# Gram columns before the norm lengths, two query lengths moved, and sums of squares with the head matrix as stationary

**Trace summary.** How to read it: one execution, slowest core, us unless ns; L and a number is a source line. 1 busy time by engine, 2 the same in 40 slices (tenths; PEclk the granted TensorE clock), 3 DMA queues, 4 the chain that set the end, 5 groups by cost and what they waited for, 6 DMA issues and landing times.

```text
span 1360.4 us, 16684 instructions
## 1 busy us (share of the span) xinstructions
PE 1254.3 (92%) x6360; PEld 631.2 (46%) x6360; DVE 499.4 (37%) x1173; ACT 244.2 (18%) x471; POOL 193.4 (14%) x178
## 2 busy tenths in 40 slices
PE   5999998998899888897999999999997999998994
PEld 3444473644445655565455543434333343433441
DVE  4069694223364666666144452221211211111100
ACT  4000033123203333443111111000000000000000
POOL 2000002522200000000000002021221222121121
PEclk9999998899999889999999999999999999999998
DMA  7010110010011011030552266999999999999992
GB/s 273 0 63 0 62 46 17 1 64 6 8 73 45 7 38 36 5 129 1 208 217 108 87 265 234 424 402 406 405 408 410 415 403 399 392 391 415 414 377 44
DMA packets 52477, 261.83 MB, mean 192 GB/s; under 512 B 22771, under 2 KB 23043, under 8 KB 40108
## 3 DMA queue, kind: packets, MB, share of 16 engines
q1 hardware_dynamic: 42684, 243.74, 44.2%
q0 software_dynamic: 9520, 16.82, 5.1%
q10 hardware_dynamic: 192, 0.18, 0.1%
HBM read 245.96 MB, written 29.93 MB: 203 GB/s over the span
## 4 chain that ended last, share of the span: by engine, by line
PE 61%; DMA 16%; issue 8%; DVE 7%; POOL 4%; DVEq 2%; ACT 1%; SPq 0%; POOLq 0%; ACTq 0%
PE ps L1260 23%; PE ps L964 10%; DMA arena<-in_ex_down 8%; PE ps L1154 8%; PE ps L968 4%; DMA out<-arena 3%; PE ps L1095 3%; PE ps L1126 2%; DMA arena<-h_rows,arena 2%; POOL arena L2211 2%; DMA arena<-in_ex_gate 2%; PE ps L1111 1%; DVE arena L1643 1%; PE ps L1247 1%; POOL arena L2207 1%
## 5 line engine op out<-in xcount | busy, mean ns | idle before, releaser
L1260 PE MATMUL ps<-arena 128*32 128x512 f32 (+2 forms) x2496 | 489.6, 597 | 18.9 <-DMA arena<-in_ex_down 7.7
L1260 PEld LDWEIGHTS ps<-arena 128*32 128x32 f32 (+2 forms) x2496 | 172.3, 131 | 296.0 <-issue 291.6
L968 PE MATMUL ps<-arena 128*128 128x512 f32 x384 | 173.7, 605 | 0.0
L964 PE MATMUL ps<-arena 128*128 128x512 f32 x320 | 137.6, 592 | 0.0
L1804 DVE TENSOR_TENSOR arena<-arena,ps 128x512 f32<-128x512 f32 x23 | 15.8, 689 | 274.2 <-PE ps L1260 274.0
L2300 POOL DMA_INDIRECT out<-arena x38 | 60.7, 1598 | 380.5 <-DMA out<-arena 215.7
L1154 PE MATMUL ps<-arena 128*128 128x512 f32 x256 | 113.3, 595 | 0.8 <-DVE arena L1680 0.8
L968 PEld LDWEIGHTS ps<-arena 128*128 128x128 f32 x384 | 72.6, 195 | 83.1 <-issue 81.5
L964 PEld LDWEIGHTS ps<-arena 128*128 128x128 f32 x320 | 60.7, 190 | 76.7 <-issue 76.7
L1810 DVE TENSOR_SCALAR arena<-ps,arena 128x1024 f32<-128x1024 f32 x23 | 29.5, 1284 | 150.5 <-PE ps L1260 146.4
L1154 PEld LDWEIGHTS ps<-arena 128*128 128x128 f32 x256 | 47.8, 190 | 54.9 <-issue 53.6
(11 more groups left out here) (314 smaller groups left out, 1153.2 us busy)
## 6 DMA issues: line engine op xcount, KB each, us to landing
arena<-in_ex_gate SPq DMA_DIRECT2D x32, 2048.0 KB, 23.9
arena<-in_ex_up SPq DMA_DIRECT2D x32, 2048.0 KB, 21.2
arena<-in_ex_down SPq DMA_DIRECT2D x32, 2048.0 KB, 24.7
arena<-in_w_in SPq DMA_DIRECT2D x5, 2048.0 KB, 8.1
arena<-in_x SPq DMA_DIRECT2D x16, 512.0 KB, 6.1
arena<-bias_by_distance SPq DMA_DIRECT2D x4, 1024.0 KB, 5.7
arena<-in_w_out SPq DMA_DIRECT2D x8, 512.0 KB, 6.9
out<-arena SPq DMA_DIRECT2D x8, 512.0 KB, 2.7
```

Source lines behind the costliest of these rows:

```text
L964: last = mm(ps[:, bank, :], w[:, k, col:col + P], hT[:, k, m * 512:(m + 1) * 512], **f)
L968: last = mm(ps[:, bank, :], hT[:, k, m * P:(m + 1) * P], w[:, k, 0:512], **f)
L1260: last = mm(ps[r0:r1, to, :], rowsT[:, k, r0:r1], weights[buf][:, k, cols], start=(k == 0), stop=(k == n_k - 1))
```

**Old kernel.**

| what | value |
|---|---|
| time, median of 3 runs | 1365.24 us (1364.95 to 1366.78) |
| the profiled execution | 1362.34 us, span 1360.4 us |
| PE / DVE / ACT / POOL busy in the span | 1254.3 / 499.4 / 244.2 / 193.4 us |
| PE busy, 204 to 238 us | 28.67 of 34 us, mean granted clock 0.90 |
| PE busy, 238 to 272 us | 33.88 of 34 us, mean granted clock 0.82 |
| PE busy, 306 to 340 us | 30.55 of 34 us, mean granted clock 1.00 |
| granted clock 212 to 220, 220 to 224, 224 to 228 us | 0.71, 0.72, 1.00 |
| granted clock 256 to 264, 264 to 272, 272 to 276 us | 0.73, 0.50, 0.82 |
| DMA rate in the last 15 of 40 slices but the very last | 377 to 424 GB/s |

**Reference program.**

```python
h = _rms_norm(x, norm_mix[layer])
proj = h @ w_in[layer]
dq, dk, dv, dz, da, db, aq, ak, av, cu = jnp.split(proj, offsets, axis=-1)
# gated DeltaNet: short convolution, silu, then per head of 64
qkv = jax.nn.silu(_causal_depthwise_conv(jnp.concatenate([q, k, v], axis=-1), conv_w))
q = _l2norm(q) * (DN_HEAD_DIM ** -0.5)      # x * rsqrt(sum(x * x) + EPS)
k = _l2norm(k)
g = -jnp.exp(a_log) * jax.nn.softplus(a + dt_bias)
G = jnp.cumsum(g, axis=-1)                   # inside each chunk
a_mat = jnp.where(strict, jnp.einsum('bhnid,bhnjd->bhnij', kb, k) * decay, 0.0)
# attention: per head of 64
q = _rms_norm(heads(q), q_norm) * (AT_HEAD_DIM ** -0.5)
k = _rms_norm(heads(k), k_norm)
```

**Patch.** The diff does five things. The reduction and the division for the first two query tiles move up in VectorE's order, among the last operations of the convolution branch. The squares of the DeltaNet's queries and keys move from GpSimd to VectorE. Their sums over the heads are made with a 32-column head matrix as the stationary operand, into four groups of 32 partitions, with 512 moving columns; VectorE copies these 128x1024 sums to SBUF and TensorE turns them with eight transposes. The sums of g over the chunks become a step of their own, two projection steps earlier. And `chunk_columns` of a tile comes before the length and division of the query or key tile, not behind them.

```diff
--- before.py
+++ after.py
@@ -908,18 +908,29 @@
                     last = tr(ps[:, 4 + j % 2, c * P:(c + 1) * P], stage[:, j % 2, c * P:(c + 1) * P], ident)
                 last.then_inc(qk_turned, 1)
 
-            def sums_of_squares():
+            def gate_sums():
 
                 pe.wait_ge(gate_v, 2)
                 pe.wait_ge(cv_varsb, 1)
                 mm(ps[:, 6, 0:32], tri, g_col, start=True, stop=True)
-                mm(ps[:, 6, 32:64], ones, g_col, start=True, stop=True)
+                mm(ps[:, 6, 32:64], ones, g_col, start=True, stop=True).then_inc(sums_mm, 1)
+
+            def sums_of_squares():
+
+                pe.wait_ge(gate_v, 3)
                 pe.wait_ge(dn_squared, 4)
-                heads = bd[:, 0:P:HD]
+                heads = bd[:, 0:P:4]
+                for half in range(2):
+                    for c in range(4):
+                        last = mm(ps[32 * c:32 * c + 32, 6 + half, :], heads, dn_sq[:, c, half * 512:(half + 1) * 512],
+                                  start=True, stop=True)
+                last.then_inc(sums_mm, 1)
+
+            def turn_sums():
+
+                pe.wait_ge(gate_v, 4)
                 for t in range(TILES):
-                    for c in range(4):
-                        at = 64 + (c // 2) * 32 + 4 * t + 2 * (c % 2)
-                        last = mm(ps[:, 6, at:at + 2], dn_sq[:, c, t * P:(t + 1) * P], heads, start=True, stop=True)
+                    last = tr(ps[:, 6 + t // 4, (t % 4) * P:(t % 4 + 1) * P], junk[:, t * P:(t + 1) * P], ident)
                 last.then_inc(sums_mm, 1)
 
             def chunk_decay(t):
@@ -927,7 +938,7 @@
                 if t:
                     pe.wait_ge(chunk_v, 2 * t)
                 else:
-                    pe.wait_ge(gate_v, 3)
+                    pe.wait_ge(gate_v, 5)
                     pe.wait_ge(dn_silu, 6)
                 for h in range(4):
                     mm(ps[:, 7, h * P:(h + 1) * P], g_col[:, 4 * t + h:4 * t + h + 1].to_broadcast([P, P]), tri,
@@ -990,8 +1001,12 @@
                     last.then_inc(cv_var, 1)
                 if n > FIRST_QK and n - FIRST_QK - 1 < 16:
                     turn_qk(n - FIRST_QK - 1)
+                if n == FIRST_QK + 4:
+                    gate_sums()
+                if n == FIRST_QK + 5:
+                    sums_of_squares()
                 if n == FIRST_QK + 6:
-                    sums_of_squares()
+                    turn_sums()
 
 
             D0, D1, D2, PV, TB = 0, 1, 2, 3, 4
@@ -1447,12 +1462,33 @@
             nc.vector.reciprocal(junk, junk).then_inc(cv_varsb, 1)
             for c in range(2, 6):
                 dn_conv(c)
+
+            def lengths_of(j):
+
+                v.wait_ge(qk_sq, j + 1)
+                nc.vector.tensor_reduce(ss2[:, j % 2, :], sqb.rearrange("p (h d) -> p h d", d=HD), AX.X, ALU.add)
+                nc.vector.drain()
+                if j < 8:
+                    ts(ss2[:, j % 2, :], ss2[:, j % 2, :], HD * EPS, None, ALU.add).then_inc(qk_ss, 1)
+                else:
+                    ts(ss2[:, j % 2, :], ss2[:, j % 2, :], 1.0 / HD, EPS, ALU.mult, ALU.add).then_inc(qk_ss, 1)
+
+            def divided(j):
+
+                v.wait_ge(qk_rs, j + 1)
+                s3 = stage[:, j % 2, :].rearrange("p (h d) -> p h d", d=HD)
+                tt(s3, s3, bc_h(rs2[:, j % 2, :]), ALU.mult).then_inc(qk_normed, 1)
+
+            lengths_of(0)
             v.wait_ge(cv_rstd, 1)
             tt(yc, yc, bc_f(junk, 2), ALU.mult).then_inc(cv_normed, 1)
+            divided(0)
+            lengths_of(1)
 
             v.wait_ge(act_took, 4 + 8 + 4 + 8)
             tt(zg.rearrange("p t (h d) -> p (t h) d", d=HD), zg.rearrange("p t (h d) -> p (t h) d", d=HD),
                bc_f(par[:, P_ON:P_ON + HD], TILES * DN_HEADS), ALU.mult).then_inc(zg_done, 1)
+            divided(1)
 
             a8 = ab[:, :, 0:4]
             b8 = ab[:, :, 4:8]
@@ -1491,6 +1527,12 @@
                 tt(of_bank(at_out_b[:, t % 2]), ps[:, 6:8, 0:256].rearrange("p b (c n) -> p b c n", c=2), of_bank(decay[:, t]),
                    ALU.mult).then_inc(chunk_v, 1)
 
+            def squared(chunks):
+
+                for c in chunks:
+                    v.wait_ge(dn_silu, (3, 4, 1, 2)[c])
+                    tt(dn_sq[:, c, :], dconv[:, c, :], dconv[:, c, :], ALU.mult).then_inc(dn_squared, 1)
+
             for j in range(16):
                 if j == 3:
                     v.wait_ge(gate_a, 2)
@@ -1499,12 +1541,11 @@
                     nc.vector.drain()
                     stt(g3, t13, -1.0, bc_f(ea, TILES), ALU.mult, ALU.mult)
                     nc.vector.drain().then_inc(gate_v, 1)
-                if j == 7:
+                    squared((2, 3))
+                if j == 4:
                     v.wait_ge(sums_mm, 1)
                     nc.vector.tensor_copy(Gc, ps[:, 6, 0:32])
                     nc.vector.tensor_copy(Gtot, ps[:, 6, 32:64])
-                    ts(q_eps, ps[:, 6, 64:96], EPS, EPS * HD, ALU.add, ALU.mult)
-                    ts(k_len, ps[:, 6, 96:128], EPS, None, ALU.add)
                     nc.vector.drain().then_inc(gate_v, 1)
                 if j == 8:
                     v.wait_ge(gate_a, 3)
@@ -1516,18 +1557,24 @@
                     nc.vector.drain().then_inc(gate_v, 1)
                 if 9 <= j:
                     chunk_scaled(j - 9)
-                v.wait_ge(qk_sq, j + 1)
-                nc.vector.tensor_reduce(ss2[:, j % 2, :], sqb.rearrange("p (h d) -> p h d", d=HD), AX.X, ALU.add)
-                nc.vector.drain()
-                if j < 8:
-                    ts(ss2[:, j % 2, :], ss2[:, j % 2, :], HD * EPS, None, ALU.add).then_inc(qk_ss, 1)
-                else:
-                    ts(ss2[:, j % 2, :], ss2[:, j % 2, :], 1.0 / HD, EPS, ALU.mult, ALU.add).then_inc(qk_ss, 1)
-                v.wait_ge(qk_rs, j + 1)
-                s3 = stage[:, j % 2, :].rearrange("p (h d) -> p h d", d=HD)
-                tt(s3, s3, bc_h(rs2[:, j % 2, :]), ALU.mult).then_inc(qk_normed, 1)
-                if 9 <= j:
                     chunk_columns(j - 9)
+                if j >= 2:
+                    lengths_of(j)
+                    if j == 5:
+                        v.wait_ge(sums_mm, 2)
+                        nc.vector.tensor_copy(junk.rearrange("p (b n) -> p b n", b=2), ps[:, 6:8, :])
+                        nc.vector.drain().then_inc(gate_v, 1)
+                    if j == 6:
+                        v.wait_ge(sums_mm, 3)
+                        for half in range(2):
+                            sums = ps[:, 6 + half, :].rearrange("p (t m s) -> p t m s", t=4, s=16)[:, :, :, 0]
+                            here = slice(16 * half, 16 * half + 16)
+                            ts(q_eps[:, here].rearrange("p (t h) -> p t h", t=4), sums[:, :, 0:4], EPS, EPS * HD, ALU.add, ALU.mult)
+                            ts(k_len[:, here].rearrange("p (t h) -> p t h", t=4), sums[:, :, 4:8], EPS, None, ALU.add)
+                        nc.vector.drain().then_inc(gate_v, 1)
+                    divided(j)
+                    if j == 3:
+                        squared((0, 1))
             chunk_scaled(TILES - 1)
             chunk_columns(TILES - 1)
 
@@ -2035,10 +2082,10 @@
                     f(t2, t2, ACT.Ln, bias=1.0)
                     f(t4, t4, ACT.Ln, bias=1.0).then_inc(gate_a, 1)
                 if n == FIRST_QK + 7:
-                    act.wait_ge(gate_v, 3)
+                    act.wait_ge(gate_v, 5)
                     f(lnk, k_len, ACT.Ln).then_inc(gate_a, 1)
                 if n == FIRST_QK + 8:
-                    act.wait_ge(gate_v, 4)
+                    act.wait_ge(gate_v, 6)
                     f(eG, Gc, ACT.Exp)
                     f(ekd, ekd, ACT.Exp)
                     f(k_len, lnk, ACT.Exp, scale=0.5)
@@ -2209,10 +2256,6 @@
                 if j >= 2:
                     pool.wait_ge(qk_normed, j - 1)
                 tt(rs2[:, j % 2, :], ss2[:, j % 2, :], half_neg, ALU.pow).then_inc(qk_rs, 1)
-                if j in (3, 4):
-                    for n, c in enumerate(((2, 3), (0, 1))[j - 3]):
-                        pool.wait_ge(dn_silu, 2 * (j - 3) + n + 1)
-                        tt(dn_sq[:, c, :], dconv[:, c, :], dconv[:, c, :], ALU.mult).then_inc(dn_squared, 1)
 
             for n in range(2):
                 pool.wait_ge(blocks_out[n], 64 * TILES // 2)
```

**Forecast.** TensorE was taken to bound the kernel from 205 to 371 us. Savings of 5.8, 10.9 and 8.1 us summed to 24.8 us, carried whole to the end: 1340.5 us predicted, between 1335 and 1349.

**After the run.** The edit saved 1.6% of the run time.

| | before | after |
|---|---|---|
| time, median | 1365.1 us (1362.9 to 1366.78, 4 runs) | 1341.48 us (1341.22 to 1344.14, 4 runs) |
| profiled execution | 1362.34 us, span 1360.4 us | 1341.66 us, span 1339.8 us |
| last record of the projection starts | 421.4 us | 393.9 us |
| from there to the first record of the output projection | 230.6 us | 236.4 us |
| from there to the end of the span | 708.4 us | 709.5 us |

The kernel became 23.6 us faster: ratio 0.9844, interval 0.9805 to 0.9884. In the two profiles the projection ends 27.5 us earlier, and 5.8 + 1.1 us are given back behind it. So the profiled executions differ by 20.7 us and the medians by 23.6: the profiled execution of the kernel before, 1362.34 us, was shorter than its four runs in the table.

A forecast was written before the change was run, and what follows sets the result against it.

The forecast's parts named there:

- First part: First query tile's turn: the 5.33 us wait for VectorE and the lower clock behind it mostly go; net 5.8 us.
- The other allowance: At the third query tile, which ScalarE takes late because VectorE's gates come later: 1 us of new wait.
- Second part: The 64 narrow products and the slowed step behind them, replaced by 32-column products and eight turns: net 10.9 us.
- Third part: Decay products' seven waits for the gram columns, which stood behind a division needing GpSimd, go: 8.1 us.
- The carry to the end: Stages behind the projection start from its end, so all were expected to move along by the whole 24.8 us.
- The slower ways: Weight stream's end stays, and VectorE's squares delay divisions so TensorE waits and its clock falls: about 1369 us; slower 0.02.

**Why the prediction held, and which steps missed.**

**The main cause.** The kernel is 23.6 us faster because TensorE, which sets the pace of the projection, no longer has three losses there: a wait for the first query tile with a clock fall behind it (6.4 us), a block of 64 two-column products that took 11.7 us and brought the clock to 1.2 GHz (11.1 us with the step behind it and less the products that replace it), and seven waits for VectorE's gram columns (9.9 us). That is 27.4 us in the profiles, of which 6.9 us were lost again behind the projection. Put back one at a time, the three moved the end of the projection by 5.8, 9.3 and 9.9 us, and the time by 6.8, 7.2 and 12.8 us. The forecast was 24.8 us, with 5.8, 10.9 and 8.1 us for the parts and all of it carried to the end.

**First part: 5.8 forecast, 6.4 measured.** I had expected that some 1 us of the wait would remain, as a long VectorE product stands before the division. It was 1.29 us, but VectorE was free again at 210.9 us, when the product ended; what came last was GpSimd's power, which had started beside the product, took 3.62 us and ended at 212.4 us. With the product moved behind the division the power took 1.65 us and the wait was gone. So the product does stand in the way, through GpSimd: from the product's end at 210.94 us to the power's at 212.44 us are 1.50 us, about what the power takes alone. By the Trainium skill, "SBUF — State Buffer", section "SBUF: two separate sides", a VectorE operation with two SBUF inputs and a GpSimd operation that reads SBUF exclude each other for the whole instruction; the trace agrees. The other allowance, 1 us of new wait for the third tile, was not needed: its copy did come late, 1.35 us behind the end of its step, but its division ended at 227.20 us, 0.7 us before its turn started at 227.89 us.

**Second part: 10.9 forecast, 11.1 in the two profiles.** I had priced the new products by a row of the experts' stage with the same shape (13.94 us for 128 records gives 1.74 us for 16) and the turns at 1.2 us; they took 1.96 and 1.04 us. The price of the old block, though, is no fixed number. In a second profile of the kernel before it took 9.04 instead of 11.7 us, the step behind it 8.67 instead of 9.27 us: 3.3 of the 3.9 us by which that projection ended earlier. One profile had shown the expensive side. In that second profile twenty narrow products ran in 2 us at the full clock and eleven at half, so I estimate 6.4 us for the 64 at the full clock; by this some 7 of the 14 us that the block and the slowing of the step behind it cost (11.7 + 2.2) were the clock, and the rest was the products themselves. That the block is the cause, and not the squares on GpSimd, is shown: with the block alone put back, and the squares left on VectorE, the projection ended 9.3 us later. The squares on GpSimd account for 0.3 us.

**Third part: the term that was mis-sized.** I took the 8.1 us of the profile's row of waits for the gram columns as the gain. With only the columns put back, a step with a chunk took 10.84 us, and without that 9.43 us: 1.41 us against the 1.15 us that the row counts each time, so seven gave 9.9 us. A waiting product also loses the overlap with the one before it: unhindered, the decay products, which stand in the middle of a step, start 0.16 us before the listed end of the step's first half, and their group is 0.10 us shorter.

**The carry to the end: the step that failed.** I let the whole 24.8 us move through the later stages. The projection gave 27.4 us in the profiles, and the attention stage took 5.8 us more, at a granted clock of 0.93 instead of 0.96, with the same instructions and no more idle time; 1.1 us more were lost behind it. It is no fixed price of the change: with only the normalising product of the convolution branch moved behind the first division, the changed kernel began the stage at 393.7 instead of 393.9 us and took 231.0 us for it, at 0.96. That is one profile, on another chip. A second profile of the changed kernel gave 237.0 us, and one of the kernel before 232.7 us, so both profiles of the changed kernel are above both of the kernel before. Whether the change makes the longer stage more likely, and what decides in which executions the clock falls there, stays open.

**Luck.** The forecast of 1340.5 us landed 1 us from the median because two errors met: 2.6 us too little in the sum, and several us given back behind the projection, which I had put at nothing.

**The slower ways.** I had feared that the end of the experts' weight stream would not move, and that VectorE's added squares would delay the divisions. Neither came: from the output projection on, the two profiles take 708.4 and 709.5 us, so that part moved along whole, and the only turn that waits in the kernel after is the first.

**What to carry to other kernels.**

A wait in front of pipelined products costs more than its row says; compare the period of the step with and without it. Products with very few moving columns can keep TensorE busy and still cost the clock. Where each loads a full 128x128 stationary operand for a two-column result, try the small matrix as the stationary operand: here 11.7 us became 1.96 us and 1.04 us of turns. Before a term with a clock fall is booked, look at a second execution: here the same block differed by 2.7 us between two profiles of one kernel, and a stage that no edit touched took 230.6 to 240.9 us in eight profiles of six kernels.

**What the runs showed of the hardware.**

- TensorE without a gap of idle time fell from 2.4 to 1.2 GHz (granted 1.00 to 0.50) while two-column products ran, and the next step of full-width products took 8.7 to 9.3 us instead of 7.03. The engine's busy share alone does not tell the clock.
- Where the clock falls and for how long differs between executions of one kernel: the narrow block took 11.7 and 9.04 us, the changed kernel's eight runs spread over 1338.15 to 1344.21 us, and seven of the kernel before on one chip over 1356.45 to 1365.7 us. The Trainium skill, "TensorE: Matmul & The Clock Gate", section "What's actually happening", says that the monitor behind the clock runs freely and is not reset by the kernel, so that transitions shift from run to run; the two profiles of the narrow block agree in that the clock stayed at 1.00 for the first 2 us of the block in one and for the first 4 us in the other, but no run here isolates the reason.
- 64 products of a 128x128 stationary operand with two moving columns ran at twenty in 2 us at a granted clock of 1.00 and at eleven in 2 us at 0.50, with the weight loads busy all the time.
- GpSimd's power on 128x8 elements took 1.64 us alone and 3.62 us when a VectorE product of 128x2048 with two SBUF inputs had started 0.17 us earlier.
